# Expert weights in 2 MB transfers of 16 KB per partition, with nine slots and interleaved rows

**Profile.** One profiled execution on the slowest core, in us unless ns is written; L12 is line 12 of the kernel. 1 busy time (PEld: TensorE's weight loads), 2 busy tenths in 40 slices (PEclk: granted clock), 3 DMA queues, 4 the chain that ended last, 5 costly groups with the idle time before them and its releaser, 6 DMA issues.

```text
span 2577.1 us, 27321 instructions
## 1 busy us (share of the span) xinstructions
PE 2343.6 (91%) x11369; PEld 1529.8 (59%) x11369; DVE 867.6 (34%) x1272; ACT 535.1 (21%) x1131; POOL 964.3 (37%) x462
## 2 busy tenths in 40 slices
PE   7999999999999999898899997899888888888886
PEld 5777787888887876665588886443323323232322
DVE  3664844555302037645404463111011110111012
ACT  3263543111002025566301102000000000000001
POOL 6545655888776752111078885000000000000000
PEclk9999999999999999999999998899999999999999
DMA  5212232332222221111023236799999999999996
GB/s 166 83 49 66 82 99 98 98 98 98 98 98 70 96 82 47 36 66 34 1 98 98 98 127 264 298 417 417 417 417 416 416 417 417 418 417 417 417 418 278
DMA packets 172917, 531.63 MB, mean 206 GB/s; under 512 B 10018, under 2 KB 92155, under 8 KB 139515
## 3 DMA queue, kind: packets, MB, share of 16 engines
q1 hardware_dynamic: 171355, 524.51, 52.5%
q10 hardware_dynamic: 1440, 5.37, 0.5%
HBM read 525.66 MB, written 4.19 MB: 206 GB/s over the span
## 4 chain that ended last, share of the span: by engine, by line
PE 74%; DMA 14%; DVE 8%; ACT 2%; issue 2%; POOL 1%; SPq 0%; ACTq 0%; DVEq 0%; POOLq 0%
DMA arena<-in_w_exp_up 9%; PE ps L2057 9%; PE ps L1389 7%; PE ps L2030 7%; PE ps L1391 7%; PE ps L1390 7%; PE ps L1709 5%; DMA ring<-in_w_exp_up 4%; PE ps L1988 2%; PE ps L1481 2%; PE ps L1407 2%; PE ps L1405 2%; PE ps L1406 2%; PE ps L1483 1%; PE ps L1482 1%
## 5 line engine op out<-in xcount | busy, mean ns | idle before, releaser
L518 POOL TENSOR_TENSOR w_lo<-ring,w_hi 128x1024 fp32r<-128x1024 f32 x222 | 547.7, 2467 | 239.7 <-ACT w_hi L625 224.3
L515 POOL TENSOR_TENSOR w_hi<-ring,one 128x1024 fp32r<-128x1024 f32 x196 | 383.6, 1957 | 387.8 <-PE ps L1391 179.3
L582 POOL TENSOR_TENSOR arena<-arena 128x512 f32<-128x512 f32 x8 | 8.4, 1048 | 810.7 <-PE ps L2000 794.0
L1389 PE MATMUL ps<-h_hi,w_hi 128*128 128x512 f32 x656 | 255.7, 390 | 0.8 <-DVE arena L1221 0.8
L1391 PE MATMUL ps<-h_hi,w_lo 128*128 128x512 f32 x656 | 255.3, 389 | 0.0
L1390 PE MATMUL ps<-h_lo,w_hi 128*128 128x512 f32 x656 | 255.3, 389 | 0.0
L2030 PE MATMUL ps<-ring,arena 128*64 128x512 f32 x944 | 213.1, 595 | 42.0 <-DMA ring<-in_w_exp_up 40.4
L2030 PE MATMUL ps<-arena 128*64 128x512 f32 x944 | 213.0, 595 | 40.9 <-DMA arena<-in_w_exp_up 40.9
L2030 PEld LDWEIGHTS ps<-arena 128*64 128x64 f32 x944 | 71.5, 137 | 179.0 <-issue 178.7
L2030 PEld LDWEIGHTS ps<-ring,arena 128*64 128x64 f32 x944 | 71.1, 137 | 179.4 <-issue 177.4
L911 ACT ACTIVATE arena<-ps 64x1024 f32<-64x1024 f32 x32 | 30.8, 1010 | 567.9 <-PE ps L2030 567.9
(11 more groups left out here) (331 smaller groups left out, 4125.2 us busy)
## 6 DMA issues: line engine op xcount, KB each, us to landing
ring<-in_w_exp_gate SPq DMA_DIRECT2D x59, 1024.0 KB, 23.9
ring<-in_w_exp_up SPq DMA_DIRECT2D x59, 1024.0 KB, 24.9
arena<-in_w_exp_gate SPq DMA_DIRECT2D x59, 1024.0 KB, 23.9
arena<-in_w_exp_up SPq DMA_DIRECT2D x59, 1024.0 KB, 25.2
arena<-in_w_exp_down SPq DMA_DIRECT2D x54, 1024.0 KB, 19.8
ring<-in_w_exp_down SPq DMA_DIRECT2D x52, 1024.0 KB, 22.7
ring<-in_w_in SPq DMA_DIRECT2D x34, 1024.0 KB, 5.1
ring<-in_ffn_w_up SPq DMA_DIRECT2D x22, 1024.0 KB, 5.0
```

The costliest lines, as they stand in the source:

```text
L515: nc.gpsimd.tensor_tensor(hi, w, one[:].unsqueeze(2).to_broadcast(list(w.shape)), ALU.mult).then_inc(w_high, 1)
L518: nc.gpsimd.tensor_tensor(lo, w, hi.bitcast(f32), ALU.subtract).then_inc(w_split, 1)
L1389: mm(o, w[0][:, k, :], h[0][:, k, 0:ntok], start=(k == 0), stop=False)
```

**Timings so far.**

| what | before |
|---|---|
| time, median of 3 runs | 2581.69 us (2575.68 to 2581.75) |
| profiled execution: its time, its span | 2578.88 us, 2577.1 us |
| PE busy | 2343.6 us (91%) |
| DVE, ACT, POOL busy | 867.6, 535.1, 964.3 us |
| chain that ended last | PE 74%, DMA 14%, DVE 8% |
| read from HBM | 525.66 MB |
| mean rate over the span | 206 GB/s |
| rate in slices 27 to 39 of 40 (64 us each) | 416 to 418 GB/s |

**Reference program.**

```python
def expert_choice_ffn(h, w_router, w_gate, w_up, w_down):
    cap = max(1, EC_FACTOR * s // N_EXPERTS)              # 64 tokens for each of 16 experts
    aff = jax.nn.softmax(jnp.einsum('bsd,de->bse', h, w_router), axis=-1)
    g, idx = lax.top_k(jnp.swapaxes(aff, 1, 2), cap)
    xe = h[bidx, idx]                                     # 16 x 64 x 1024
    a = jnp.einsum('becd,edf->becf', xe, w_gate)          # w_gate, w_up: 16 x 1024 x 2048
    u = jnp.einsum('becd,edf->becf', xe, w_up)
    ye = jnp.einsum('becf,efd->becd', jax.nn.silu(a) * u, w_down)   # w_down: 16 x 2048 x 1024
    ye = ye * g[..., None]
    return jnp.zeros_like(h).at[bidx, idx].add(ye)

def second_block(x, mem, ...):                            # x: the output of a first block
    x = x + three gated attention branches of rmsnorm(x), merged @ w_out
    x = x + expert_choice_ffn(rmsnorm(x, ffn_norm_g), w_router, w_exp_gate, w_exp_up, w_exp_down)
    return rmsnorm(x, final_norm_g)
```

**Change tried.** One transfer now carries 2 MB, and each partition receives 16 KB that lie in one piece in DRAM: for gate and up two neighbouring rows of 8 KB (partition p holds rows 2p and 2p+1 of 256), for down four neighbouring rows of 4 KB (rows 4p to 4p+3 of 512). Before, a piece was one row: 8 KB for gate and up, 4 KB for down. There are nine slots of 2 MB in the same memory, with semaphores of their own. `given_back` tells after which count of `e_chunks` a slot of two k is free. PE still computes in steps of 128 rows, and takes the two halves of a slot one after the other. So that tokens and weights agree on their rows, the gather of the tokens reads every second column of h2 as its stationary operand, and the transpose every fourth column of act_tok. The very last transfer is split into two halves of 1 MB, with a semaphore each.

```diff
@@ -25,7 +25,7 @@
 NE, CAP, FE = 16, 64, 2048
 PAIRS, FT = NE // 2, FE // P
 NS, SLOT = 8, 2048
-ES = 18
+ES = 9
 ARENA = 31360
 RS = 4
 HALF = SLOT // 2
@@ -206,10 +206,9 @@
         xn2 = ar(0, TT, D)
 
         hflat = hT[:].rearrange("p k n -> p (k n)")
-        eslot = ([ring[:, 6, :], ring[:, 7, :], ar(4096, SLOT), ar(6144, SLOT)]
-                 + [ar(17408 + SLOT * i, SLOT) for i in range(4)]
-                 + [ring[:, i, :] for i in range(6)]
-                 + [ar(27136, SLOT), ar(29184, SLOT), hflat[:, 0:SLOT], hflat[:, SLOT:2 * SLOT]])
+        eslot = ([ring[:, 6:8, :].rearrange("p s n -> p (s n)"), ar(4096, 2 * SLOT), ar(17408, 2 * SLOT), ar(21504, 2 * SLOT)]
+                 + [ring[:, i:i + 2, :].rearrange("p s n -> p (s n)") for i in (0, 2, 4)]
+                 + [ar(27136, 2 * SLOT), hflat])
 
         mk_kept = nc.dram_tensor("mk_kept", (P, KT, MEM), f32, kind="Internal").ap()
         mv_kept = nc.dram_tensor("mv_kept", (P, 2, D), f32, kind="Internal").ap()
@@ -220,8 +219,8 @@
         landed = [sem(f"landed{i}") for i in range(RS)]
         in_x = [sem(f"in_x{t}") for t in range(TT)]
         in_vec, in_small, in_moe, in_mem = sem("in_vec"), sem("in_small"), sem("in_moe"), sem("in_mem")
-        elanded = [landed[i - 8] if 8 <= i < 8 + RS else in_x[i - 12] if 12 <= i < 12 + TT else
-                   in_vec if i == 16 else sem(f"elanded{i}") for i in range(ES)]
+        elanded = [sem(f"elanded{i}") for i in range(ES)]
+        last_landed = sem("last_landed")
         w_high, w_highA, w_split, w_used = (sem(n) for n in ("w_high", "w_highA", "w_split", "w_used"))
         e_chunks, slots_ready, tr_ps = sem("e_chunks"), sem("slots_ready"), sem("tr_ps")
         pool_c, dve_c = sem("pool_chain"), sem("dve_chain")
@@ -372,10 +371,8 @@
 
         split_end = [max(n + 1 for n, h in enumerate(halves) if h[0] == c) for c in range(NCH)]
 
-        dense_landed = [16 * len(range(i - 8, NCH, RS)) if 8 <= i < 8 + RS else 16 if 12 <= i < 12 + TT else 16 * 13 if i == 16 else 0
-                        for i in range(ES)]
-        ECH = 48
-        NEC = ECH * PAIRS
+        ECH = 12
+        NEC = ECH * NE
         wg_e, wu_e, wd_e = (I[n][0] for n in ("w_exp_gate_2", "w_exp_up_2", "w_exp_down_2"))
 
         units = []
@@ -450,35 +447,40 @@
 
             def expert_chunk(n):
 
-                q, c = n // ECH, n % ECH
-                a, i = c // 24, c % 24
-                e = 2 * q + a
+                e, i = n // ECH, n % ECH
                 dst = eslot[n % ES]
-                if i < 16:
+                if i < 8:
                     w, k = (wg_e, wu_e)[i % 2], i // 2
-                    src = w[e, k * P:(k + 1) * P, :]
+                    src = w[e, 2 * k * P:2 * (k + 1) * P, :].rearrange("(p j) n -> p (j n)", j=2)
                 else:
-                    src = wd_e[e, (i - 16) * 2 * P:(i - 15) * 2 * P, :].rearrange("(j p) n -> p j n", p=P)
-                    dst = dst.rearrange("p (j n) -> p j n", j=2)
-                sp.dma_start(dst, src).then_inc(elanded[n % ES], 16)
+                    src = wd_e[e, (i - 8) * 4 * P:(i - 7) * 4 * P, :].rearrange("(p j) n -> p (j n)", j=4)
+                if n == NEC - 1:
+                    sp.dma_start(dst[:, 0:SLOT], src[:, 0:SLOT]).then_inc(elanded[n % ES], 16)
+                    sp.dma_start(dst[:, SLOT:2 * SLOT], src[:, SLOT:2 * SLOT]).then_inc(last_landed, 16)
+                else:
+                    sp.dma_start(dst, src).then_inc(elanded[n % ES], 16)
+
+            def given_back(n):
+
+                e, i = n // ECH, n % ECH
+                return 24 * e + (4 * (i // 2) + 3 + i % 2 if i < 8 else 16 + 2 * (i - 8) + 2)
 
             sp.wait_ge(g_ps, 2 * NB * KT)
-            for n in range(4):
-                expert_chunk(n)
+            expert_chunk(0)
+            expert_chunk(1)
             sp.wait_ge(m_done, NB * KT)
-            for n in range(4, 8):
-                expert_chunk(n)
+            expert_chunk(2)
+            expert_chunk(3)
             sp.wait_ge(w_split, NH)
-            for n in range(8, 12):
-                expert_chunk(n)
+            expert_chunk(4)
+            expert_chunk(5)
             sp.wait_ge(wo2_ps, 8)
-            for n in range(12, 16):
-                expert_chunk(n)
+            expert_chunk(6)
+            expert_chunk(7)
             sp.wait_ge(rt_ps, 1)
-            for n in range(16, ES):
-                expert_chunk(n)
+            expert_chunk(8)
             for n in range(ES, NEC):
-                sp.wait_ge(e_chunks, n - ES + 1)
+                sp.wait_ge(e_chunks, given_back(n - ES))
                 expert_chunk(n)
             for t in range(TT):
                 sp.wait_ge(o_done, t + 1)
@@ -1971,8 +1973,14 @@
 
             def expert_w(n):
 
-                pe.wait_ge(elanded[n % ES], dense_landed[n % ES] + 16 * (n // ES + 1))
-                return eslot[n % ES]
+                e, i = n // 24, n % 24
+                c, part = (2 * (i // 4) + i % 2, i // 2 % 2) if i < 16 else (8 + (i - 16) // 2, i % 2)
+                m = ECH * e + c
+                if m == NEC - 1 and part:
+                    pe.wait_ge(last_landed, 16)
+                else:
+                    pe.wait_ge(elanded[m % ES], 16 * (m // ES + 1))
+                return eslot[m % ES][:, part * SLOT:(part + 1) * SLOT]
 
             def tokens_in(q, parts=(0, 1)):
 
@@ -1985,7 +1993,7 @@
                     for db in range(4):
                         for t in range(TT):
                             kb = 4 * i + db
-                            last = mm(ps[:, 6 + i, db * P:(db + 1) * P], h2[:, t, kb * P:(kb + 1) * P],
+                            last = mm(ps[:, 6 + i, db * P:(db + 1) * P], h2[:, t, 2 * P * (kb // 2) + kb % 2:2 * P * (kb // 2 + 1):2],
                                       OH[:, t, :], start=(t == 0), stop=(t == TT - 1))
                     last.then_inc(ga_ps, 1)
 
@@ -2046,7 +2054,7 @@
                         pe.wait_ge(yD_done, e)
                     for j in range(4):
                         f = 4 * i + j
-                        last = nc.tensor.transpose(ps[:, 5 - i, j * P:(j + 1) * P], act_tok[:, f * P:(f + 1) * P], ident[:])
+                        last = nc.tensor.transpose(ps[:, 5 - i, j * P:(j + 1) * P], act_tok[:, 4 * P * (f // 4) + f % 4:4 * P * (f // 4 + 1):4], ident[:])
                     last.then_inc(tr_ps, 1)
                 pe.wait_ge(tr_done, 2 * e + 2)
                 for k in range(8):
```

**Predicted.** The prediction took the sixteen DMA engines to bound the kernel from about 1630 us on. Its sum was 2581.7 - 25 (longer pieces) + 7 (coarser slots) = 2564 us, 8 times in 10 between 2553 and 2578.

**Effect.** Faster: a run takes 0.5% less time than it did.

| | before | changed kernel |
|---|---|---|
| time, median (range) | 2577.24 us (2575.68 to 2581.75, 6 runs) | 2564.7 us (2561.49 to 2568.76, 6 runs) |
| ratio, 95% interval | | 0.995 (0.9939 to 0.9962) |
| profiled execution: time, span | 2578.88, 2577.1 us | 2567.43, 2565.7 us |
| DMA packets | 172917 | 129027 |
| rate in the full slices of the experts | 416 to 418 GB/s | 427 to 428 GB/s |

The kernel is 0.5% faster, 12.5 us by the medians. The page of the changed kernel shows the new rate in its slices; these two lines are the DMA share and the rate in 40 slices of the span.

A forecast was written before the change was run, and what follows sets the result against it.

The forecast's parts named there:

- What bounds the stage: From about 1630 us on, the sixteen DMA engines bound the kernel at share 1.01 to 1.02, about 420 GB/s.
- The gain of the pieces: Expert weight stream: 384 MB all at 428 GB/s take 897 us instead of 922, removing 25 us, all on the path.
- The cost of coarser slots: Both ends of the expert stream: a later restart and more matmuls after the last up landing add 7 us.
- The part at the start: Experts' start: the stream restarts only after the second k of gate too, a quarter of 13.95 us later, +3.5 us.
- The part at the end: Experts' end: 32 matmuls instead of 16 stand behind the landing of one 2 MB up transfer, +3.7 us.
- The stream has no gap: During the experts: nine coarser slots still leave several transfers queued, so no gap in the stream was expected.
- PE's strides cost little: Gather and transposes: PE's strided stationary reads mostly fall into its idle time; no separate size given.
- the sum: Whole kernel: 2581.7 us minus 25 us saved plus 7 us coming back gives 2564 us.
- its first term: Expert weight stream: longer pieces, read at 428 GB/s, remove 25 us, all on the path.

**Why the prediction was right on the cause and the time, but oversized the change.**

**What bounds the stage.** The prediction held that the 16 DMA engines set the pace while PE waits for weights. That stands: their share is 1.01 to 1.02 in the kernel before and after, and when the same transfers were cut into pieces of 2 KB the kernel took 2661 us with nothing changed for PE but the order of the values.

**The main cause.** The kernel became faster because each piece costs its DMA engine a fixed time of 9 to 10 ns beside its bytes, and 16 KB pieces pay it less often: in the middle of the experts the stream ran at 428 instead of 417 GB/s, and the last up transfer landed 891.7 instead of 910.1 us after the first expert matmul. Shared out over 16 engines, the rates are these:

| piece | rate, from | time of one piece on its engine |
|---|---|---|
| 2 KB | 387 GB/s, changed kernel cut into 2 KB | 84.7 ns |
| 4 KB | 406 to 410 GB/s, down in the kernel before and with one piece per row again | 160 ns (at 408.5) |
| 8 KB | 421 GB/s, gate and up before; all weights with only down lengthened | 311 ns |
| 16 KB | 428 GB/s, changed kernel | 612 ns |

From step to step 2 KB more cost 75.3 to 75.8 ns, and 9 to 10 ns are left for every piece. The packets recorded in the traces, one for each piece, agree: between 1700 and 2400 us those of 2, 4, 8 and 16 KB took 88.9, 163.5, 313.9 and 615.9 ns in the mean (a few ns more than above, as the records overlap), and packets of only 4 bytes, about sixteen for each transfer, took 9 to 10 ns. The forecast had read 10 ns off the 4 KB and 8 KB stretches of the one trace and foretold 428 GB/s. The Trainium skill, on its page "DMA: Bandwidth & Descriptors" (Specifications), gives a fabric ceiling of 435 GB/s; the trace agrees, for 75.5 ns for each 2 KB on 16 engines is 434 GB/s without the fixed part. The same page of the Trainium skill (Why small descriptors are slow) names a fixed overhead of about 3 cycles for each packet on this chip. The 9 to 10 ns measured here are a fixed cost of each piece too, but no run shows where inside the engine they arise, or whether those cycles are part of them.

That it was the pieces and not the transfers was shown by giving each row a piece of its own again while the 2 MB transfers and the nine slots stayed: 2585.81 us, with 421 and 410 GB/s as in the kernel before. Between that kernel and the changed one only the pieces and the strided reads that go with them differ, and the medians lie 21.1 us apart. The strides are not the gain: with them kept and the pieces cut to 2 KB, the kernel was 96 us slower.

**The gain of the pieces, forecast at 25 us.** It is 21.1 us by those medians, and 22.1 us in the traces up to the landing of the last up transfer (913.8 against 891.7 us after the first expert matmul). To the end of the span these two traces differ by 24.5 us, but 2.4 us of that fall behind the landing, where the clock was lower, and the traced execution with one piece per row was the slowest of its ten. The forecast put all 384 MB on the path. The last 8 MB of down flow behind that landing, and down's matmuls can go on while they come; at the two rates that is about 1 us of the 25. The rest of the shortfall is of the size of the scatter between runs. When down alone got pieces of 8 KB, in the kernel before, the last up transfer landed 8.3 us sooner, but the medians fell by only 4.3 us (2.6 to 8.2): the rates are sure, what they are worth in the medians is known to a few microseconds.

**The cost of coarser slots, forecast at 7 us.** With the 2 MB transfers but one piece per row, the kernel took 1.0027 times as long as the kernel before (1.0017 to 1.0037), which is 4 to 10 us; the medians differ by 8.2 us (2577.64 us for 23 runs of the kernel before). The part at the start was right: the last up transfer landed 3.7 us later, and 3.5 had been forecast. The part at the end was undersized. Up to the end of the span it takes 47.6 us from that landing in the changed kernel, against 43.0: 3.4 us for the 16 matmuls more, where 3.7 had been forecast, and 1.1 us that no term held. From the start of the last transposes to the start of down took 2.68 us instead of 2.04, and down's matmuls 16.14 us instead of 15.68; just there the granted clock stood at 0.50, that is 1.2 GHz, for 5 us, where the kernel before had 0.79 to 0.87. The strided read is not needed to explain it: with one piece per row and no stride the eight transposes took 1.98 us at a clock of 0.54, against 1.91 us here. In the 5 us at whose end the clock fell, PE had been busy for 1.95 us. With one piece per row the clock fell earlier, and the same 32 matmuls took 10.08 instead of 7.11 us.

**The stream has no gap, and PE's strides cost little.** Forecast and seen: with 2 MB slots the share stays at 1.01 for 700 us. The strided gather of a pair's tokens took 7.55 us instead of 7.16, and PE waits for weights behind it in both kernels.

**The step that failed** is the size of the sum, above all of its first term. 18 us were to be saved; 12.5 us were (10 to 16 by the interval), since the gain of the pieces measured 21 to 22 us and not 25, and the cost of the coarser slots 8 and not 7. The absolute time of 2564 us still came out, because the sum started from 2581.7 us, the median of three runs, while six runs of the kernel before gave 2577.24 us; from there the same sum gives 2559.5 us. That hit of the time is in part luck.

**What the coarser slots' cost is not.** Giving back the first two slots in halves and splitting the last up transfer was not seen to undo it: 2561.92 us, not told apart from the 2564.7 us. The earlier start was lost when the stream ran dry twice in the next 30 us, at shares of 0.90 and 0.85. So the cost at the start isn't only the first refill: until the stream is ahead, every refill hangs on PE, and PE gives its slots back 2 MB at a time. At the end the two halves landed 2.5 us apart, the second 1.5 us later after the first expert matmul than the whole transfer in the changed kernel, so only 1.0 us was won there. What smaller slots at both ends would bring beyond these four transfers, no run shows.

**What to carry to other kernels.**

Where a stage is bound by DMA engines at full share, compare the rate in stretches whose transfers have different pieces: two rates give the fixed cost of a piece, and that gives the rate of others (here 428 GB/s for 16 KB, forecast and measured, and for 2 KB 383 forecast and 387 measured). Rows of a weight matrix that are contiguous in DRAM can be joined on a partition for nothing but a stride in another operand; the transfer need not be larger to have longer pieces than one row. A larger slot costs at both ends of the stream, at its start by the later first give-back and at its end by the work behind the last landing, so set that against the gain, and start the sum from enough runs of the kernel before: three runs and six differed by 4.5 us here, a third of the gain.

**What the runs showed of the hardware.**

The fixed cost does not fade at pieces of several KB: 4 KB pieces still gave only 406 to 410 GB/s where 16 KB gave 428. Two halves of one transfer, issued 0.4 us apart on one queue, landed in their order and 2.50 us apart, and 1 MB takes 2.45 us at 428 GB/s. The packets of a transfer do not wait until the one ahead is reported as landed: in the kernel before, down moved about 6.8 MB from the last landing of up at 2534 us to its end, of the 8.4 MB there were.
